# One encoder step on one core: the preparation of a mixer tile eight ticks earlier in the written order

## The chip, the cores and the metric

The kernel runs on one core of a Trainium2 chip. The metric is the device time of one execution in microseconds. A core has TensorE (PE, with its weight loads shown as PEld), VectorE (DVE), ScalarE (ACT), GpSimd (POOL) and SyncE (SP); each takes its own list of instructions in order, and semaphores tie the lists together.

## The reference

One inference step of one layer for 1024 prompt frames of a new stream and 64 sample frames of a running one (d_model 1024):

```python
h = rms_norm(x, ln1); proj = h @ w_in
ao = band_attention(rms_norm(aq), rms_norm(ak), av, rel_bias)   # 8 heads x 64, own chunk and 8 before
do = gated_delta(conv(dqkv), dz, db, da, state)                 # 4 heads x 128, chunked WY form
x = x + concat(rms_norm(ao), do) @ w_out
x = x + peer(rms_norm(x, ln2))                                  # 128^2 single-neuron experts, top 16 of 8 heads
```

The gated DeltaNet computes, per chunk, with kk = k k^T, decay from the cumulated log gates and beta from a sigmoid: A = strict_lower(beta kk decay), T = (I + A)^-1, u = T (beta v), w = T (beta e^gc k), v_new = u - w S, o = (q e^gc) S + (q k^T decay) v_new, and S is decayed and takes k_dec^T v_new. The chunk's inverse and the state S make a chain from chunk to chunk. The attention of a head is softmax(q k^T / 8 + bias) v over the band.

## The kernel before, in words

Four stages follow each other: the projection in, the **mixer** (line 1854, `mix_tiles`), the projection out with the routing of the tokens, and the experts. Only the mixer is touched. It works on 9 tiles of 128 rows: 8 of the prompt, one of the sample. A tile has three programs, each written once per engine as a generator that yields a time in **ticks** ahead of its instructions:

- `front(t)`: the preparation. The gates (eb1, beta, g), their cumulated sums as a column and broadcast over rows (gcol, grow, brow), RMS norm of the attention's q and k (sq, ssq, qkn) and their transposes (qT, kT), L2 norm of the DeltaNet's q and k (csq, normq, normk; ScalarE's lnq, lnk and two exponentials make csq the row scale), qkd (both scaled), k and v transposed, kbn, kd, vb, and the matrices AT (from kk) and QK (from qk). All its matmuls go through one PSUM bank, `Zb`, in turn.
- `core(t)`: the inverse by six levels, each w (matmuls), W (mask on VectorE), t and z (matmuls), T and Z (subtractions on VectorE); before them A (transposes) and Z0, Z, T0, T; after them wT, vn, o, ds with ScalarE's copies of wT, vn and o in between, the new state S, and the gated norm.
- `attend(t)`: eight heads, each sc (scores), sm (bias and maximum, VectorE), exp (ScalarE), pt (transposes), ptc (their copy, on ScalarE but for head 3, on VectorE), pv. A tile of the prompt sees itself and up to four tiles before it: 1, 2, 3, 4, then 5 blocks of keys.

`run_tiles` (line 1949) puts the programs of all tiles on one axis: `core(t)` starts at tick 38t, `attend(t)` ten ticks before it, `front(t + 1)` at 38t, and `front(0)` at -38. `interleave` (line 1835) then takes, again and again, the program with the lowest tick and writes its next instructions, so ticks set only the order on each engine, not a time. SyncE's list is written apart, in its own order: the loads of the next tile's front, the store of the tile before, the stores of keys. Between the programs the semaphores of `Steps` carry the data; the buffers from front to core exist twice, for even and odd tiles.

Around one core before, TensorE's list reads (a stroke marks the next tile's attention, f the next tile's front): A, pv1, w1, sc3, pt2, t1 z1, pv2, sc4, w2, pt3, f gcol, pv3, t2 z2, f grow, sc5, pt4, w3, f brow, pv4, t3 z3, sc6, pt5, w4, pv5, t4 z4, sc7, pt6, w5, pv6, f qT, t5 z5, f kT, pt7, w6, f normq, pv7, z6, f normk, wT, sc0', vn, f k, o ds, f v, sc1', pt0', f kk, pv0', f qk, sc2', pt1'. VectorE has sm7, W5, f qkn in level 5, and from Z6 on: f qkd, qg, sm0', f kbn kd, f vb, oss, sm1', f AT, S, the gated norm, f QK, sm2', and the start of the next core. ScalarE has, about the end of the core: f lnk and the exponentials, wT, exp0', vn, o, ptc0', exp1'.

Of the kernel before, what the change touches and what calls it, by code (L numbers as in the profile page):

```python
# [1834 lines left out]
def interleave(*programs):  # L1835

    heads = [[next(p), n, p] for n, p in enumerate(programs)]
    while heads:
        head = min(heads, key=lambda h: (h[0], h[1]))  # L1840
        try:
            head[0] = next(head[2])
        except StopIteration:
            heads.remove(head)
# [1 line left out]

KV_RING = BAND_TILES + 1
ON_DVE_PTC = 3
TILE_TICKS, HEADS_LEAD = 38, 10

(EB, EB1, BETA, APRE, AABS, AMAX, AEXP, ASP, SPL, G, GCOL, GLG, EGC, EKD, BNEG, KSC, OSS, OLN, ORS) = range(19)

# [1 line left out]
def mix_tiles(nc, I, proj, conv_out, cat_tile, outs, cs, bias, head_gain, tails, dn_small, setup):  # L1854
# [8 lines left out]
    with ExitStack() as ctx:  # L1863
# [85 lines left out]
        def run_tiles(front, core, attend):  # L1949
            def at(start, program):  # L1950
                for tick in program:
                    yield start + tick
            programs = [at(-TILE_TICKS, front(0))]
            for t in range(NT):
                programs += [at(t * TILE_TICKS, core(t)), at(t * TILE_TICKS - HEADS_LEAD, attend(t))]
                if t + 1 < NT:
                    programs.append(at(t * TILE_TICKS, front(t + 1)))
            interleave(*programs)

        @block.sync  # L1960
# [66 lines left out]
        def _(act):  # L2027
# [74 lines left out]
            def attend(t):  # L2102
# [31 lines left out]
                step(aa, "cat0", cat[:, t % 2, 0:AT_W], ao[:, :], ACT.Copy, scale=stat[:, 2:3])  # L2134
            nc.scalar.preload_act_table_set("natural_log_exp_and_others")
            run_tiles(front, core, attend)

        @block.vector
        def _(dve):
# [134 lines left out]
            def attend(t):  # L2274
                slots, at = band(t)
                nk = len(slots) * P
                for h in range(H_AT):
# [7 lines left out]
                    if h >= 2:  # L2285
# [11 lines left out]
                                   inv[:, :].unsqueeze(2).to_broadcast([P, H_AT, DH]), ALU.mult))  # L2297

            run_tiles(front, core, attend)

        @block.tensor
        def _(pe):
# [105 lines left out]
            def attend(t):  # L2408
# [16 lines left out]
                for h in range(H_AT + 2):  # L2425
# [19 lines left out]
                    if 1 <= h <= H_AT:  # L2445
# [8 lines left out]
                        done(ap_, f"pt{h - 1}", last)  # L2454

            run_tiles(front, core, attend)

# [106 lines left out]
```

## Time and profile before

| | us |
|---|---|
| median of 3 runs (lowest, highest) | 3599.68 (3599.15, 3609.57) |
| the profiled execution: time, span | 3593.25, 3591.4 |
| TensorE busy over the span | 3182.1 (89%) |
| VectorE, ScalarE, GpSimd busy | 2518.2, 1164.2, 1805.7 |
| the mixer, from the first core's A to the last tile's output | about 465 to 994 |

### The profile page before, as it was taken

Reading aid. Unit: us, or ns where it says so; the run is one execution under the profiler, and the core shown is the slowest. Engines: PE = TensorE matmul, PEld = TensorE weight load, DVE = VectorE, ACT = ScalarE, POOL = GpSimd, SP = SyncE. Lnnn points to the kernel's source line nnn. Section 1 sums busy time; section 2 is a strip of 40 time slices with the busy share of each in tenths; the row PEclk is TensorE's granted clock in tenths of the full one; section 3 lists DMA queues with packets and bytes.
Section 4 is the critical chain, followed back from the end, with each engine's and each line's share of the span. In section 5 each row is a group of like instructions: output and inputs, shape, how many; then the busy total and the mean of one; then the engine's idle time right before and its main releaser. Section 6 shows DMA issues by size and latency. Waiting matters only on the chain. (4 is left out here: it accounts for less than half of the span.)

```text
span 3591.4 us, 47481 instructions
## 1 busy us (share of the span) xinstructions
PE 3182.1 (89%) x17246; PEld 2479.5 (69%) x17246; DVE 2518.2 (70%) x5566; ACT 1164.2 (32%) x2343; POOL 1805.7 (50%) x1351
## 2 busy tenths in 40 slices
PE   5999778899979898395999998999999999999998
PEld 4999667888857777384666666666666666666665
DVE  3106556666533999995777777778877787778786
ACT  3213234343322111394333322333333333333322
POOL 1000000000000354395888888888888878888884
PEclk9999889999989988697999999999999999999999
DMA  5232211111052000098999999999999999999997
GB/s 146 91 102 81 92 47 45 39 51 35 14 189 86 27 24 18 26 273 282 413 415 417 395 396 414 413 416 414 416 415 418 412 408 412 412 412 418 411 415 299
DMA packets 320403, 916.55 MB, mean 255 GB/s; under 512 B 29345, under 2 KB 127753, under 8 KB 303681
## 3 DMA queue, kind: packets, MB, share of 16 engines
q0 software_dynamic: 167952, 612.36, 42.8%
q1 hardware_dynamic: 152240, 301.46, 23.1%
q8 instruction: 123, 2.02, 0.2%
q14 instruction: 88, 0.71, 0.1%
HBM read 846.49 MB, written 68.41 MB: 255 GB/s over the span
## 5 line engine op out<-in xcount | busy, mean ns | idle before, releaser
L1465 POOL DMA_INDIRECT ex_row_u<-in_u_rows,picked x570 | 768.2, 1348 | 188.8 <-issue 171.9
L1471 POOL DMA_INDIRECT ex_row_v<-in_v_rows,picked x576 | 755.1, 1311 | 197.7 <-issue 173.1
L1539 DVE CUSTOM_DVE_ANT_0 ex_row_u<-ex_row_u,ex_h2n 128x1024 f32<-128x1024 f32 x576 | 704.0, 1223 | 111.6 <-DMA ex_row_u<-in_u_rows,picked 110.7
L1652 PE MATMUL ex_psum_v<-ex_a_hi,ex_v_hi 128*128 128x512 f32 x1024 | 429.6, 420 | 71.0 <-DVE ex_y L1585 67.5
L1636 PE MATMUL ex_psum_u<-h2d_hi,ex_u_hi 128*128 128x512 f32 x1024 | 409.0, 399 | 5.2 <-PEq L1157 5.2
L1652 PE MATMUL ex_psum_v<-ex_a_hi,ex_v_lo 128*128 128x512 f32 x1024 | 404.0, 395 | 0.0
L1652 PE MATMUL ex_psum_v<-ex_a_lo,ex_v_hi 128*128 128x512 f32 x1024 | 402.5, 393 | 0.0
L1636 PE MATMUL ex_psum_u<-h2d_lo,ex_u_hi 128*128 128x512 f32 x1024 | 400.8, 391 | 0.0
L1636 PE MATMUL ex_psum_u<-h2d_hi,ex_u_lo 128*128 128x512 f32 x1024 | 400.1, 391 | 0.0
L1652 PEld LDWEIGHTS ex_psum_v<-ex_a_hi,ex_v_hi 128*128 128x128 f32 x1024 | 193.5, 189 | 240.6 <-DVE ex_y L1585 137.8
L1585 DVE TENSOR_TENSOR ex_y<-ex_y,ex_psum_v 128x512 f32<-128x512 f32 x504 | 334.5, 679 | 20.8 <-PE ex_psum_v L1652 20.3
L1612 PE MATMUL ex_psum_g<-ex_row_v,ex_mask 128*32 128x512 f32 x2304 | 284.6, 612 | 70.6 <-DMA ex_row_v<-in_v_rows,picked 69.2
L1502 ACT ACTIVATE ex_v_hi<-ex_v_raw 128x2048 fp32r<-128x2048 f32 x64 | 122.6, 1915 | 674.9 <-PE ex_psum_v L1652 674.9
L718 POOL DMA_DIRECT2D rt_w_raw<-in_wq x2 | 1.1, 539 | 574.4 <-POOLq L1863 574.4
L1636 PEld LDWEIGHTS ex_psum_u<-h2d_hi,ex_u_hi 128*128 128x128 f32 x1024 | 192.7, 188 | 104.4 <-issue 62.4
L1569 DVE TENSOR_TENSOR ex_act_f<-ex_act_f,ex_gate 128x512 f32<-128x512 f32 x128 | 88.7, 693 | 215.0 <-ACT ex_act_f L1510 193.1
L1652 PEld LDWEIGHTS ex_psum_v<-ex_a_hi,ex_v_lo 128*128 128x128 f32 x1024 | 193.3, 189 | 44.7
L1636 PEld LDWEIGHTS ex_psum_u<-h2d_hi,ex_u_lo 128*128 128x128 f32 x1024 | 192.8, 188 | 41.9
L1636 PEld LDWEIGHTS ex_psum_u<-h2d_lo,ex_u_hi 128*128 128x128 f32 x1024 | 193.0, 188 | 38.2
L1652 PEld LDWEIGHTS ex_psum_v<-ex_a_lo,ex_v_hi 128*128 128x128 f32 x1024 | 194.3, 190 | 33.9
L1510 ACT ACTIVATE ex_act_f<-ex_psum_u 128x512 f32<-128x512 f32 x128 | 76.4, 597 | 435.5 <-PE ex_psum_u L1636 435.5
L1612 PEld LDWEIGHTS ex_psum_g<-ex_row_v,ex_mask 128*32 128x32 f32 x2304 | 63.4, 110 | 210.5 <-issue 208.2
(363 smaller groups left out, 5885.4 us busy)
## 6 DMA issues: line engine op xcount, KB each, us to landing
ex_u_raw<-in_u SPq DMA_DIRECT2D x64, 1024.0 KB, 7.8
ex_v_raw<-in_v SPq DMA_DIRECT2D x64, 1024.0 KB
gates<-gt_out SPq DMA_DIRECT2D x8, 4096.0 KB, 16.6
ex_gate<-gates SPq DMA_DIRECT2D x64, 512.0 KB, 6.7
ex_row_u<-in_u_rows,picked POOLq DMA_INDIRECT x576, 11.9
ex_row_v<-in_v_rows,picked POOLq DMA_INDIRECT x576, 11.5
proj<-pj_out SPq DMA_DIRECT2D x36, 206.0 KB, 2.5
rt_w_raw<-in_wq SPq DMA_DIRECT2D x14, 512.0 KB, 3.5
```

What stands on the lines that cost most here:

```text
L718: pool.dma_start(self.w_raw[:, p, :, :], self.wq[p]).then_inc(self.w_first, 16)
L1465: nc.gpsimd.indirect_dma_start(row_u[:, f % UR, :], None, u_rows, bass.IndirectOffsetOnAxis(eid[:, f:f + 1], 0)).then_inc(u_row[f % UR], 16)
L1471: nc.gpsimd.indirect_dma_start(row_v[:, f % VR, :], None, v_rows, bass.IndirectOffsetOnAxis(eid[:, f:f + 1], 0)).then_inc(v_row[f % VR], 16)
L1502: nc.scalar.activation(v_hi[:, :, :], v_raw[:, :, :], ACT.Copy).then_inc(v_high, 1)
L1510: nc.scalar.activation(act_f[:, i % 2, :], psum_u[:, i % 2, :], ACT.Gelu).then_inc(active, 1)
L1539: nc.vector.tensor_tensor_reduce(row_u[:, f % UR, :], row_u[:, f % UR, :], h2n[:, n % 2, :], 1.0, 0.0, ALU.mult, ALU.add, dots[:, k % DR, ...
L1569: nc.vector.tensor_tensor(by_block, by_block, gate[:, :, j, :], ALU.mult).then_inc(gated, 1)
L1585: ins = nc.vector.tensor_tensor(y[:, d, :], y[:, d, :], psum_v[:, i % VB, :], ALU.add)
L1612: last = nc.tensor.matmul(psum_g[VQ * q:VQ * (q + 1), half, :], mask[:, k % MR, q, :], row_v[:, (4 * k + q) % VR, half * 512:(half + 1) * ...
L1636: last = nc.tensor.matmul(psum_u[:, i % 2, :], a[:, j, k, :], b[:, k, :], start=(m == 0), stop=(m == 3 * KD - 1))
L1652: last = nc.tensor.matmul(psum_v[:, i % VB, :], a[:, j, d * P:(d + 1) * P], b[:, (s - 1) % 2, j, :], start=(m == 0), stop=(m == 3 * JG - 1))
```

## The change

The constant `FRONT_LEAD = 8` is new, and each front starts that many ticks earlier on the axis, on TensorE, VectorE and ScalarE alike. No instruction is added or removed, and SyncE's list is as it was.

```diff
-TILE_TICKS, HEADS_LEAD = 38, 10
+TILE_TICKS, HEADS_LEAD, FRONT_LEAD = 38, 10, 8
...
-            programs = [at(-TILE_TICKS, front(0))]
+            programs = [at(-TILE_TICKS - FRONT_LEAD, front(0))]
             for t in range(NT):
                 programs += [at(t * TILE_TICKS, core(t)), at(t * TILE_TICKS - HEADS_LEAD, attend(t))]
                 if t + 1 < NT:
-                    programs.append(at(t * TILE_TICKS, front(t + 1)))
+                    programs.append(at(t * TILE_TICKS - FRONT_LEAD, front(t + 1)))
```

TensorE's list around a core, from the ticks: A, f gcol, pv1, w1, f grow, sc3, pt2, f brow, t1 z1, pv2, sc4, w2, pt3, pv3, t2 z2, sc5, pt4, w3, pv4, f qT, t3 z3, f kT, sc6, pt5, w4, f normq, pv5, t4 z4, f normk, sc7, pt6, w5, pv6, t5 z5, f k, pt7, w6, f v, pv7, z6, f kk, wT, f qk, sc0', vn, o ds, sc1', pt0', pv0', sc2', pt1'. VectorE has f qkn in level 3, then: T4 Z4, sm7, f qkd, f qg, W5, T5 Z5, f kbn, f kd, W6, f vb, the attention's output, Z6, f AT, f QK, sm0', the rates of the front after, oss, sm1', S, the gated norm, sm2'. ScalarE's lnk and exponentials stand ahead of ptc6 and exp7, and the copy of wT follows the attention's norm. Front 0 ends at tick -8.8, after attention 0 has its first tick at -10, but ahead of its sc0 at -9.

## Rows read from the trace of the kernel before

**Rows 1.** Table of stretches, tiles 2, 4, 6, 7: stretch, length, busy by engine, PEclk, DMA.

```profile
577.60:634.70 57.10, 49.19 (x375) 44.50 (x374) 38.21 (x95) 22.53 (x52) 0.00 (x0) 0.97 0.15 43
693.40:754.50 61.10, 55.46 (x445) 50.93 (x444) 40.30 (x95) 25.33 (x52) 0.00 (x0) 1.00 0.16 44
...
815.50:876.50 61.00, 55.35 (x444) 50.83 (x443) 40.19 (x95) 25.32 (x52) 0.00 (x0) 1.00 0.13 38
876.50:940.70 64.20, 58.55 (x444) 53.82 (x443) 40.22 (x96) 25.32 (x52) 0.00 (x0) 0.95 0.07 20
```

**Rows 2.** TensorE's waits, 640 to 940 us: for whom, total us, times, longest.

```profile
PE mx_bank L2400 <- ACT mx_vn L2029: 7.4, 5, 1.5
PE mx_bank L2393 <- ACT mx_wT L2029: 5.3, 5, 1.1
```

**Rows 3.** Timeline, sc4 to t2 of tile 5: start, length, engine, line, operands.

```profile
763.77 1.19 PEld L2442 LDWEIGHTS mx_bank<-mx_kT,mx_qT 64*128 64x128 f32 x10
...
765.08 0.97 PEld L2310 LDWEIGHTS mx_bank<-mx_T,mx_AT 128*128 128x128 f32 x8
...
765.97 0.58 PEld L2453 LDWEIGHTS mx_bank<-mx_consts,mx_prob 128*128 128x128 f32 x5
...
766.52 0.30 PEld L2318 LDWEIGHTS mx_bank<-mx_small,mx_consts 128*128 128x128 f32 x2
...
766.83 0.82 DVE L2282 COPY mx_probT<-mx_bank 128x640 f32<-128x640 f32 x1 [3.32 <-PE mx_bank L2453]
...
769.23 0.97 PEld L2310 LDWEIGHTS mx_bank<-mx_W,mx_Z 128*128 128x128 f32 x8 [0.33 <-DVE mx_W L2248]
```

**Rows 4.** Timeline, normq to o of tile 5.

```profile
793.76 0.30 PEld L2344 LDWEIGHTS mx_bank<-mx_csq,mx_consts 128*128 128x128 f32 x2
...
794.93 0.69 ACT L2029 ACTIVATE mx_csq<-mx_bank,mx_consts 128x512 f32<-128x512 f32 x1 [1.11 <-PE mx_bank L2344]
...
798.73 0.67 ACT L2029 ACTIVATE mx_csq<-mx_bank,mx_consts 128x512 f32<-128x512 f32 x1
...
800.70 1.22 DVE L2214 TENSOR_TENSOR mx_qkd<-mx_cy,mx_csq 128x1024 f32<-128x1024 f32 x1 [3.08 <-ACT mx_csq L2029]
801.20 0.30 PEld L2393 LDWEIGHTS mx_bank<-mx_vb,mx_Z 128*128 128x128 f32 x2 [1.25 <-ACT mx_wT L2029]
...
801.96 0.69 DVE L2215 TENSOR_TENSOR mx_qg<-mx_qkd,mx_qg 128x512 f32<-128x512 f32 x1
...
803.73 1.13 DVE L2219 TENSOR_SCALAR mx_kbn<-mx_bank,mx_small 128x128 f32<-128x128 f32 x4
...
804.44 0.57 ACT L2029 ACTIVATE mx_vn<-mx_bank 128x512 f32<-128x512 f32 x1
804.77 1.12 DVE L2222 TENSOR_SCALAR mx_kd<-mx_bank,mx_small 128x128 f32<-128x128 f32 x4
805.13 0.30 PEld L2400 LDWEIGHTS mx_bank<-mx_S,mx_qg 128*128 128x128 f32 x2 [1.68 <-DVE mx_kbn L2219]
```

**Rows 5.** Timeline, kk and pv0 to w1 of tile 6.

```profile
810.25 0.97 PEld L2310 LDWEIGHTS mx_bank<-mx_qkd 128*128 128x128 f32 x8
...
810.56 0.70 ACT L2029 ACTIVATE mx_probT<-mx_bank 128x640 f32<-128x640 f32 x1 [2.08 <-PE mx_bank L2453]
...
811.37 1.19 PEld L2433 LDWEIGHTS mx_bank<-mx_vh,mx_probT 128*128 128x128 f32 x10 [0.15 <-issue]
...
818.86 0.97 PEld L2310 LDWEIGHTS mx_bank<-mx_T,mx_AT 128*128 128x128 f32 x8 [1.22 <-DVE mx_T L2244]
```

**Rows 6.** Timeline, end of front 0: sc2 of tile 0 and Z0.

```profile
464.52 0.79 PE L2442 MATMUL mx_bank<-mx_kT,mx_qT 64*128 64x128 f32 x2
...
465.76 0.68 DVE L2240 TENSOR_TENSOR mx_W<-mx_AT,mx_consts 128x512 f32<-128x512 f32 x1
```

**Rows 7.** Timeline, a tile's load of pj and its first use.

```profile
790.06 0.38 SPq L1966 DMA_DIRECT2D mx_pj<-proj  x1
...
817.10 0.19 ACT L2029 ACTIVATE mx_small<-mx_pj 128x4 f32<-128x4 f32 x1
```

## The prediction

> **What bounds the kernel now.** I read the table of stretches first, cut at the starts of the tiles' cores (TensorE's transposes of line 2369). The mixer's core and attention run from 465.5 to 994 us; after it stand the projection out, the routing and the experts, which the change does not touch, so whatever the mixer gains or loses goes to the end of the kernel whole. In the steady tiles (4 to 6) a period of 61.0 us holds 55.35 us of busy TensorE, 40.2 of VectorE, 25.3 of ScalarE [rows 1]: TensorE is the dense engine, and 5.65 us per tile is all that any new order could win. Period 7 holds the same work in 64.2 us; its granted clock is 0.95 where the steady ones have 1.00, so one fall to the lower level costs about 3.2 us.
>
> The list of TensorE's waits says what these pauses are, over five tiles: `o` waits for ScalarE's copy of vn (7.4 us, 1.48 a tile), vn for the copy of wT (5.3, 1.06 a tile) [rows 2]. The timeline of one tile shows more: pv3 waits for the one probability copy that VectorE makes (the copy starts at 766.83, t2 follows at 769.23), w1 for T (1.22 us) [rows 3, 5]. The kernel is a set of strict queues: each engine takes instructions in order of tick, so a pause is set by what stands before it as much as by what it needs.
>
> **The change, part by part.** All 9 fronts move 8 ticks back on the lists of TensorE, VectorE and ScalarE. Nothing is added or removed: the 55.35 us of TensorE work stay. What changes is which independent work lies in which hole. Before, the front's late steps (k, v, kk, qk) lay beside wT, vn, o and the first heads; now they lie in levels 5 and 6 of the inverse, and its early steps (the rates, gcol) lie around the start of a core. I go through the tile and compare each pause.
>
> *Waits that go.* (a) vn on wT: ScalarE made the front's lnk, exp and rs (798.73 to 800.7) before it could copy wT, and TensorE stood until 801.20 [rows 4]. With these three at ticks 17 to 19 the copy follows wT at once, under qk and sc0: -1.06. (b) o on vn: a copy starts 0.31 us after the loads of its matmuls end (pt0's end at 810.25, where kk's begin, and the copy starts at 810.56 [rows 5]), and o goes 0.69 us after the copy's start (804.44 to 805.13 [rows 4]), so 1.0 us is the floor now that exp0 is early enough to be out of its way; against 1.48: -0.5. (c) gcol (0.3 us, 766.52 [rows 3]) now fills a part of w1's wait: -0.28.
>
> *Waits that come.* (d) gcol is gone from before pv3, which still waits for the same VectorE copy: +0.28. (e) pv0 of the next tile: the copy starts 0.31 us after its transposes and pv0 can go 0.81 us after that (810.56 to 811.37 [rows 5]). That hole of 1.12 us held kk (0.97) and 0.15 us of idle; kk is gone: +0.95. (f) Level 5: VectorE's new order is sm7, qkd, qg, W5. Count from nk's start. lnk starts 1.17 us later (793.76 to 794.93 is the same pair for nq), qkd 1.97 after lnk (798.73 to 800.70); qkd and qg take 1.22 and 0.69 [rows 4], then W5 0.7 (a pass of qg's size): t5 can start at 5.8 us. TensorE has nk (0.95), sc7 (1.31), pt6 (0.55), w5 (0.89) and pv6 (1.2) to do in between, the lengths being distances of starts, or a group's own load time [rows 3 to 5]: 4.9 us. So +0.9, where before W5 had only qkn0 ahead and t5 did not wait. (g) Level 6: kbn and kd (2.16 us from 803.73 to the end of kd [rows 4]) begin when Z5 is through, and w6 starts at that same moment; v needs kd, because both use the one bank of the front, and TensorE has only w6 (0.9) before it: +1.25. Before, o and ds stood there and covered it. (h) wT no longer has nk in front and waits for Z6: +0.1.
>
> Sum of a steady tile: -1.06 -0.5 -0.28 +0.28 +0.95 +0.9 +1.25 +0.1 = +1.6 us. Two moved groups carried an issue gap of 0.15 us each that the rows put beside such switches (811.37 [rows 5]); they may go with them: I take +1.3. Ends: with (d) to (h) all hidden, a tile wins 1.84; with (f) at the whole of qkd and qg (1.9) and (g) at the whole of kbn and kd (2.2) it loses 3.6. I stay near the middle because each term is a difference of starts in one tile that repeats exactly (61.0 to 61.1 us three times [rows 1]).
>
> *The first four tiles.* They see 1 to 4 blocks of keys, so the attention groups that cover (f) are shorter. Tile 2 has 57.1 us with 49.2 busy [rows 1]. At three blocks of five, sc7, pt6 and pv6 (3.06 us) shrink by 1.2 us; up to all of that is added to (f), at least nothing: I take half, +0.6, so +1.9 each.
>
> *The start.* Front 0 ran beside attention 0: sc0 and sc1 of tile 0 lay between its steps, and sc2 started at 464.52, Z0 at 465.76 [rows 6]. Now front 0 ends (its chain does not get shorter, it is alone) before sc0 is allowed to go, so from 464.52 on sc0, sc1, pt0, pv0, sc2, pt1 run in a row, each pair across VectorE and ScalarE, with the rates of front 1 between sm0 and sm1. sc2 to Z0 is 1.24 us for one head; two more heads, and the round trip of the rates (before, eb1 to the last of them after T), give some 4 us: +4.0, between 2.5 (the two heads alone) and 5.
>
> *The end.* Tile 8's period has no front in either kernel: 0. SyncE's list is not moved. The load of pj was issued at 790.06 and first used at 817.10 [rows 7]; 27 us of slack against the 13 us that 8 of 38 ticks are: no load becomes late, and this one is issued earlier itself, as qkn0 frees pj earlier. The key store waits for qkn and leaves earlier too: 0.
>
> Total: periods 0 to 3, 4 x 1.9 = 7.6; periods 4 to 7, 4 x 1.3 = 5.2; start 4.0: +16.8, which I round to +16. The profiled execution took 3593.25 us (span 3591.4), so that execution would take 3609. The median of the runs is 3599.68, 6.4 us more, and against it I say **3616**.
>
> **A rule weighed.** The rows show VectorE idle 3.08 us a tile before qkd, for ScalarE, and TensorE waiting behind that for wT and vn [rows 4, 2]. The Trainium skill ("Perfetto Trace Analysis", Optimization Strategy) says to find the gaps on the dense engine and make the dependency behind them start sooner. The change does just that, and by the rule the 2.54 us a tile of rows 2 would be won. By the rows those two win 1.56, and the same early start takes the cover from three other places.
>
> **The rivals.**
> 1. *The tail wins (faster).* vn and o stop waiting, since ScalarE comes to their copies at once, and (e), (f), (g) stay hidden, because TensorE still has heads to run there. Place: wT to o; price: both waits of rows 2 whole, -2.54 a tile, eight tiles, -20, plus the start's 4: -16, 3584. It decides from the point where t5 and v start without a pause. For it: these are the two longest waits of the stretch. Against: the lengths in (f) and (g) leave 0.9 and 1.25 us uncovered. (It is also what the rule weighed above would give.)
> 2. *An even trade.* (f) and (g) come out at half (-1.1), so a steady tile is +0.2 and an early one +0.8: 4.0 in eight, plus the start's 4: +8, 3608. For it: sums of small differences; against: the first tiles have less cover.
> 3. *The clock falls oftener.* The pauses gather in fewer and longer holes; tiles 4 to 6, which kept 1.00, then fall as tile 7 did, 3.2 us each [rows 1]: +16 +10 on 3600, 3626. For it: tile 7 fell with the same pauses as tile 6, so the edge is near; against: three tiles in a row held. The Trainium skill ("TensorE: Matmul & The Clock Gate", HAM oscillation) makes repeated pauses between bursts the cause of such falls, and tile 7 is what agrees here.
> 4. *It does not do what it says.* If the front waited for a load, its ticks would mean nothing; the slack [rows 7] excludes that.
>
> **How the numbers follow.** Forecast 0.50, clock 0.12, even trade 0.25, tail wins 0.13. A measurement of this kernel tells about 0.3% (10.8 us) from no change. The forecast's own range is 3606 to 3626 (1 us a tile either way, the start 2 either way); about four fifths of it lies above 3610.5, which with the clock rival and a little of the even trade gives slower 0.58; same 0.30 (the rest of the forecast, the even trade, some of the tail case); faster 0.12. To leave out two in ten the range goes from 3596, past the even trade, to 3631, past the clock.
>
> **What would show it.** Distance of A to A in tiles 4 to 6: 62.3 for 61.0. TensorE's waits: vn on wT gone, o on vn near 1.0; new ones at v for kd (1.2), at t5 for W5 (0.9), pv0 at 1.1; VectorE's idle before qkd shorter than 3.1. A of tile 0 some 4 us later. It is wrong if t5 or v starts without a pause, or if the steady period is below 61.

## The result: 31 us slower, and the profile after

| | before, us | after, us |
|---|---|---|
| median (runs) | 3607.68 (7) | 3638.55 (7) |
| ratio, 95% interval | | 1.0091 (1.0067 to 1.0116) |
| the changed kernel, a later set of 7 runs | 3609.5 (22) | 3629.91, 1.007 (1.0048 to 1.0092) |
| profiled execution: time, span | 3593.25, 3591.4 | 3655.3, 3653.5 |
| its mixer, first Z0 to last cat1 | 527.97 | 556.19 |

The forecast was +16 us with a range to 3631; the sign was right, the size half, and 3638.55 lies outside the range. The profiled execution was the slowest of its seven. The first view is the table of stretches of the changed kernel, now cut at Z0 of each tile's core (line 2240): length, busy time by engine, granted clock (the number ahead of the last two). These are tiles 2 and 4 to 8 of its first profile, the counterpart of [rows 1].

```profile
589.96:648.24 58.28, 49.38 (x372) 44.33 (x371) 38.22 (x96) 22.50 (x52) 0.00 (x0) 0.97 0.14 42
...
711.31:777.91 66.60, 61.47 (x449) 56.78 (x448) 40.59 (x96) 25.88 (x53) 0.00 (x0) 0.91 0.12 32
777.91:842.56 64.65, 58.22 (x440) 53.29 (x439) 40.58 (x95) 25.28 (x52) 0.00 (x0) 0.95 0.16 45
842.56:906.84 64.28, 59.15 (x449) 54.55 (x447) 40.50 (x96) 25.76 (x53) 0.00 (x0) 0.94 0.11 33
906.84:970.78 63.94, 57.51 (x440) 52.64 (x439) 39.47 (x88) 24.69 (x49) 0.00 (x0) 0.96 0.08 25
970.78:1026.19 55.41, 49.03 (x340) 45.60 (x338) 23.15 (x46) 14.05 (x29) 0.00 (x0) 0.86 0.02 9
```

Each of tiles 4 to 7 has a fall of the clock now (0.91 to 0.96), where before only tile 7 of these had one. To see the order alone, the distance of one instruction to its like in the next tile is taken where the clock held in between (it was 1.00 from the first to the second of these). The timeline of TensorE has sc0 of tile 7 and of tile 8 here:

```profile
893.31 1.38 PE L2442 MATMUL mx_bank<-mx_kT,mx_qT 64*128 64x128 f32 x10
...
955.41 1.16 PE L2442 MATMUL mx_bank<-mx_past_kT,mx_qT 64*128 64x128 f32 x8
```

62.10 us, against 61.0 before: the order costs a steady tile 1.1 us (forecast 1.3). The list of TensorE's waits, 640 to 960 us, is the counterpart of [rows 2]:

```profile
PE mx_bank L2310 <- DVE mx_W L2248: 5.1, 10, 1.0
PE mx_bank L2433 <- ACT mx_probT L2029: 4.8, 7, 0.9
PE mx_bank L2400 <- ACT mx_vn L2029: 4.7, 6, 0.8
PE mx_bank L2354 <- DVE mx_kd L2222: 4.6, 5, 0.9
PE mx_bank L2433 <- DVE mx_probT L2282: 4.4, 5, 0.9
```

vn's wait for wT is gone; t and z now wait for W, pv0 for its copy, v for kd. Line by line, in the timeline of tile 5 (TensorE, then VectorE's part of level 5; counterpart of [rows 4, 5]):

```profile
817.74 1.16 PE L2310 MATMUL mx_bank<-mx_W,mx_Z 128*128 128x128 f32 x8 [0.75 <-DVE mx_W L2248]
822.64 0.66 PE L2354 MATMUL mx_bank<-mx_consts,mx_cy 128*128 128x128 f32 x4 [0.91 <-DVE mx_kd L2222]
829.38 0.49 PE L2393 MATMUL mx_bank<-mx_vb,mx_Z 128*128 128x128 f32 x2
832.22 0.46 PE L2400 MATMUL mx_bank<-mx_S,mx_qg 128*128 128x128 f32 x2 [0.78 <-ACT mx_vn L2029]
838.02 1.30 PE L2433 MATMUL mx_bank<-mx_vh,mx_probT 128*128 128x64 f32 x10 [0.89 <-ACT mx_probT L2029]
...
815.15 1.22 DVE L2214 TENSOR_TENSOR mx_qkd<-mx_cy,mx_csq 128x1024 f32<-128x1024 f32 x1
816.40 0.69 DVE L2215 TENSOR_TENSOR mx_qg<-mx_qkd,mx_qg 128x512 f32<-128x512 f32 x1
817.01 0.68 DVE L2248 TENSOR_TENSOR mx_W<-mx_bank,mx_consts 128x512 f32<-128x512 f32 x1
```

qkd has no idle before it any more, and vn (829.38) starts without a wait, which is what the change gives. W5 (817.01) stands behind qkd and qg, so t5 waits 0.75 us; v waits 0.91 for kd, pv0 0.89 for its copy.

The start: QK of tile 0 stood at 464.63 before and its Z0 at 465.76 [rows 6]; below, that QK first, then both in the changed kernel:

```profile
464.63 0.69 DVE L2235 TENSOR_TENSOR mx_QK<-mx_bank,mx_dec 128x512 f32<-128x512 f32 x1 [2.17 <-PE mx_bank L2310]
```

```profile
464.79 0.69 DVE L2235 TENSOR_TENSOR mx_QK<-mx_bank,mx_dec 128x512 f32<-128x512 f32 x1 [2.17 <-PE mx_bank L2310]
470.00 0.68 DVE L2240 TENSOR_TENSOR mx_W<-mx_AT,mx_consts 128x512 f32<-128x512 f32 x1
```

So front 0 ends when it did, and Z0 stands 5.2 us behind QK where it stood 1.1: 4.1 us later.

For the clock's part I add, over the stretches from Z0 to Z0, length x (1 - clock) x 2: the time at 1.2 GHz. It is 37.6 us before and 86.7 after. (After the mixer this execution took 2627.3 us, the one before 2597.7, but two later profiles of the changed kernel 2608.4 and 2605.0, and one of the kernel before 2611.4: that part varies by 14 to 22 us from one execution of the same kernel to the next, so the 30 us between the first two are not put down to the change.)

### The profile page after: what moved, and what is told of

It reads as the page before. It is cut to its first block and busy times, and to the rows that moved or that the text cites. A ratio compares the mean times of both kernels' runs of the same rounds, so it can differ in the third digit from the quotient of the medians.

```text
span 3653.5 us, 47473 instructions
## 1 busy us (share of the span) xinstructions
PE 3219.6 (88%) x17246; PEld 2508.3 (69%) x17246; DVE 2520.8 (69%) x5566; ACT 1166.0 (32%) x2343; POOL 1832.4 (50%) x1351
## 5 line engine op out<-in xcount | busy, mean ns | idle before, releaser
L1471 POOL DMA_INDIRECT ex_row_v<-in_v_rows,picked x576 | 788.3, 1369 | 199.7 <-issue 172.5
```

The costliest lines, as they stand in the source:

```text
L1471: nc.gpsimd.indirect_dma_start(row_v[:, f % VR, :], None, v_rows, bass.IndirectOffsetOnAxis(eid[:, f:f + 1], 0)).then_inc(v_row[f % VR], 16)
```

## The experiments

Theory 1: new pauses cost some 13 us by themselves, and because of them the clock falls oftener, which costs the rest. Theory 2: the falls were chance, or the loss lies behind the mixer.

**Both kernels profiled again** (no edit).

> The changed kernel profiled once more. Theory 1 (new pauses cost some 1.1 us in a steady tile, and the granted clock falls oftener because of them): a steady tile without a fall again takes 62.1 us, the mixer from the first Z0 to the last cat1 again some 555 us against 527, with most of the 88 us at the low clock, perhaps at other tiles. Theory 2 (the falls of the first profile were chance, and the loss lies in the experts): the mixer takes about 540 us, with as few falls as before (39 us at the low clock).

> The kernel before profiled once more. Theory 1: again 61.0 us for a steady tile, some 39 us at the low clock in the mixer, and the mixer within 5 us of 527. Theory 2: the low time varies from one execution to the next as much as it differed between the kernels, 30 to 90 us.

In its two profiles the kernel before repeats itself: 527.0 us from Z0 to cat1, 36.3 at the low clock, its falls in the same tiles. The changed kernel took 543.1 with 51.1, and a third profile, below, 550.0 with 74.9. Tile 7 of the kernel before, then tiles 5 to 7 of the changed one's second profile:

```profile
878.07:942.28 64.21, 58.55 (x444) 53.83 (x442) 40.24 (x97) 25.32 (x53) 0.00 (x0) 0.95 0.06 18
```

```profile
776.59:838.70 62.11, 55.66 (x445) 50.96 (x443) 40.61 (x95) 25.51 (x53) 0.00 (x0) 1.00 0.15 44
838.70:902.39 63.69, 57.25 (x445) 52.43 (x444) 40.54 (x96) 25.53 (x53) 0.00 (x0) 0.97 0.13 36
902.39:964.50 62.11, 55.66 (x444) 50.87 (x442) 39.49 (x87) 24.91 (x50) 0.00 (x0) 1.00 0.07 20
```

Each of tiles 4 to 7 is 62.11 us or that plus a fall. So the pauses are fixed, while the falls vary from execution to execution, but in three profiles were never as few as before. Theory 1 holds in kind; its 555 us with 88 at the low clock missed, and by the length alone 543.1 is nearer to theory 2's 540. The 62.11 us are what theory 2 has no place for.

> The changed kernel a third time, timed beside the others. Its two profiles so far have a mixer (first Z0 to last cat1) of 556.2 us with 87 us at the low clock, and of 543.1 with 51. If the falls vary from one execution to the next while the pauses do not, the clean tiles are 62.1 us again, the mixer lies near 0.38 us for each microsecond at the low clock above some 523, and the time between 3625 and 3645. If the first profile was the exception, the median is near 3627.

3629.91 us, 1.007 (1.0048 to 1.0092). Its mixer, 550.0 us, is what 0.38 us for each of 74.9 at the low clock above 523 gives (551.5); its low time lies between those of the first two profiles.

**Spare work in the pauses.** The transposes write a bank that nothing reads then; their results are not used. In short:

```diff
+            def spare(bank, n):
+                for _ in range(n):
+                    tr(bank[:, 0:P], ident, ident)
...
+                    if s == 1:
+                        spare(Y, 8)
                     on(pe, cd, t, "T" if s == 1 else f"Z{s - 1}")
...
+                        if h == 2 and t >= 1:
+                            spare(Zb, 7)
                         on(pe, ad if h - 2 == ON_DVE_PTC else aa, t, f"ptc{h - 2}")
...
+                spare(X, 6)
                 on(pe, ca, t, "vn")
```

and likewise at v, t5, qT and pv3 (in the kernel before: at w1, o, vn, qT and pv3), 5 to 8 at a place (up to 10 in the kernel before).

> The changed kernel with spare transposes (6 to 8 of 0.11 us, into a bank that nothing reads then) put on TensorE ahead of seven of its waits in each tile: w1 for T, t5 for W5, o for vn, v for kd, qT for qkn, pv0 and pv3 for their copies. They compute nothing that is used and end about when the wait ends. Theory 1: the falls of the clock go (mixer's low time from 88 to below 40 us, but for the first 10 to 20 us after front 0), the steady tile stays near 62.1 to 62.5, and the kernel gains 15 us or more on the changed kernel, to some 3620 us. Theory 2: the time stays within 5 us of the changed kernel, whatever the clock shows.

> The kernel before with the same spare transposes ahead of its own five waits (w1, o, vn, qT, pv3). Theory 1: its falls go too (tiles 0 to 2, 7 and 8), which is worth some 0.4 us for each of 39 us at the low clock, about -10 to -15 us, unless the spare work delays what follows it by as much. Theory 2: no change within 5 us.

The changed kernel, filled, took 3613.01 us, 1.0004 (0.9988 to 1.002): nearly all of its loss against the kernel before is gone. The kernel before, filled, took 3600.19, 0.9962 (0.9939 to 0.9985): it beats both. Tile 5 of the first, tiles 5 and 7 of the second:

```profile
762.62:824.60 61.98, 60.76 (x491) 55.59 (x490) 40.61 (x95) 25.52 (x53) 0.00 (x0) 1.00 0.15 44
```

```profile
754.97:815.94 60.97, 59.67 (x481) 54.58 (x479) 40.24 (x95) 25.34 (x53) 0.00 (x0) 1.00 0.16 44
...
876.91:937.88 60.97, 59.67 (x481) 54.57 (x479) 40.26 (x96) 25.33 (x53) 0.00 (x0) 1.00 0.06 20
```

The spare work delays nothing (61.98 for 62.10), and the fall in tile 7 [rows 1] is gone; those of tiles 0 to 2 are fewer, not gone. The pair also prices the low clock: before, Z0 to cat1 is 8.7 us longer with 23 us more of it (0.38 each), after, 31.2 us with 80 (0.39). Taken down to no low clock at 0.38, the kernels have 513.8 and 522.4 us: the order costs 8.6 us there and 4.1 at the start, 12.7 in all. The medians of the two filled kernels, 12.8 us apart, say the same. Theory 2 falls.

**Which pauses make the clock fall.**

> The changed kernel with spare transposes at three of the seven waits alone: o for vn, pv0 for its copy, w1 for T, all between vn and w1, the 15 us around a core's start. Theory 1a (the falls are decided where these three pauses stand close together): the falls go as with all seven filled, steady tiles at 62.0 us with a granted clock of 1.00, about 3613 us. Theory 1b (any pause counts alike): half of the gain, about 3625. Theory 1c (the pauses inside the inverse decide): near the changed kernel, 3635.

> The changed kernel with spare transposes at the other four waits: pv3, qT, t5 and v, inside the inverse. Theory 1a: the falls at the cores' starts stay, 3630 us or more. Theory 1b: about 3625. Theory 1c: about 3613.

With o, pv0 and w1 filled, 3610.59 us, 1.0012 (0.9989 to 1.0034); with the four inside the inverse filled, 3625.55, 1.0046 (1.0026 to 1.0066). Tiles 1 and 5 of the first, tile 6 of the second:

```profile
532.53:592.44 59.91, 51.21 (x349) 45.89 (x348) 36.93 (x96) 21.21 (x52) 0.00 (x0) 0.89 0.14 40
...
772.25:834.29 62.04, 57.98 (x465) 53.09 (x464) 40.59 (x95) 25.51 (x53) 0.00 (x0) 1.00 0.15 44
```

```profile
839.74:905.35 65.61, 63.22 (x469) 58.28 (x468) 40.53 (x97) 25.52 (x52) 0.00 (x0) 0.92 0.13 37
```

By the profiles the falls of tiles 4 to 7 hang on the pauses around the core's start (theory 1a): none with these three filled, all four with the four others filled, though busy time is then 63.2 of 65.6 us in tile 6. By the times the split is less clean: 3625.55 is theory 1b's figure, not the 3630 or more of 1a. Whether the four give anything back is not shown, since a changed kernel without spare work in any steady tile, in the section on the start, also took only 1.0042. Tiles 0 and 1 still fall in the first kernel (0.88 and 0.89) and held better with all seven filled (0.97 each): there the inverse seems to have its share.

> The changed kernel with spare transposes (8 of 0.11 us) at one wait alone, pv0 for its copy, where kk stood before the change. Theory 1a': of the pauses between vn and w1 this new one decides the falls, since o's and w1's pauses stood there before and the clock mostly held: steady tiles at 62.1 us and 1.00, about 3613 us as with three filled. Theory 1b': the clock needs all three pauses filled; then most falls stay and the time is 3622 to 3635.

> The changed kernel with spare transposes (8) at w1's wait for T alone, the last of the three pauses around the core's start. If this pause decides the falls (the falls of all profiles begin within a few us of it), tiles 4 to 7 hold 1.00 at 62.05 us as with three filled, and the time is 3611 to 3618. If it takes the whole group of pauses, falls stay in at least two of these tiles, and the time is 3620 or more.

> The changed kernel with spare transposes at pv0 and at w1, o for vn left as it is. If two of the three are enough, tiles 4 to 7 hold 1.00 and the time is 3611 to 3618; if o's pause has its part too, some falls stay, and the time lies between that and 3627.

3626.62 us (1.0043; 1.0025 to 1.0062), 3618.66 (1.0025; 1.0002 to 1.0048) and 3610.66 (1.0011; 0.999 to 1.0032). Tiles 4 and 6 with pv0 alone, tiles 4 and 5 with pv0 and w1, and tiles 4 to 6 with w1 alone:

```profile
707.56:771.36 63.80, 58.06 (x453) 53.42 (x452) 40.62 (x95) 25.51 (x53) 0.00 (x0) 0.97 0.15 42
833.53:897.29 63.76, 58.02 (x453) 53.31 (x451) 40.54 (x96) 25.51 (x53) 0.00 (x0) 0.97 0.13 36
```

```profile
703.85:767.54 63.69, 58.92 (x461) 54.08 (x460) 40.60 (x95) 25.52 (x53) 0.00 (x0) 0.97 0.15 42
767.54:829.66 62.12, 57.34 (x461) 52.60 (x460) 40.61 (x96) 25.51 (x53) 0.00 (x0) 1.00 0.15 44
```

```profile
704.60:769.21 64.61, 59.38 (x456) 54.91 (x456) 40.61 (x96) 25.76 (x53) 0.00 (x0) 0.95 0.15 42
769.21:832.97 63.76, 58.10 (x453) 53.20 (x452) 40.60 (x95) 25.49 (x53) 0.00 (x0) 0.97 0.14 42
832.97:895.14 62.17, 56.51 (x453) 51.73 (x452) 40.53 (x97) 25.52 (x53) 0.00 (x0) 1.00 0.13 37
```

No single pause decides. Of tiles 4 to 7, two still fall with pv0 filled (4 and 6), three with w1 (4, 5 and 7), two with both (4 and 6), none with three. These are single profiles, and the unfilled kernel's second one had two falls as well, so the times say more: w1 and pv0 together give as much (1.0011) as three (1.0012), w1 alone a good part (1.0025), and pv0 alone (1.0043) no more than a kernel without spare work has shown (1.0042). The theory that the new pause at pv0 does it alone falls; that o's pause is needed is not shown. With w1 filled, the falls of tiles 5 and 7 begin some 16 us behind Z0, inside the inverse, so not every fall begins beside w1's pause, as was expected there.

**The start.**

```diff
-                programs += [..., at(t * TILE_TICKS - HEADS_LEAD, attend(t))]
+                programs += [..., at(t * TILE_TICKS - HEADS_LEAD - (0 if t else FRONT_LEAD), attend(t))]
```

> The changed kernel with the attention of tile 0 eight ticks earlier too, so that its heads lie between the steps of front 0 as they did before. If the start's 4 us are the heads that now run after front 0, the time from QK of tile 0 to its Z0 falls by 4 us and so does the whole; if the chain of front 0 or a load sets the start, nothing moves. The later tiles do not change under either.

A miss: 3635.52 us (1.0088; 1.0054 to 1.0122), and Z0 came 6.1 us after QK. The edit also put later heads of tile 0 ahead of its core, so it could not isolate the start. The next moves only ticks below 8.6:

```diff
+            def first_heads(program):
+                for tick in program:
+                    yield tick - HEADS_LEAD - (FRONT_LEAD if tick < 8.6 else 0)
```

> The changed kernel with only the first two heads of tile 0's attention (ticks below 8.6) eight ticks earlier, which gives back the order of the kernel before around the end of front 0. If the start's 4 us are those heads, Z0 of tile 0 follows QK of tile 0 after 1.2 us again instead of 5.2, and the whole gains 3 to 5 us; if not, it stays at 5 us. The falls of the later tiles stay under both.

VectorE's QK of tile 0, the first of front 1's rates, sm2 and Z0 in it:

```profile
467.66 0.69 DVE L2239 TENSOR_TENSOR mx_QK<-mx_bank,mx_dec 128x512 f32<-128x512 f32 x1 [2.17 <-PE mx_bank L2314]
468.27 0.16 DVE L2165 TENSOR_SCALAR mx_small<-mx_small 128x4 f32<-128x4 f32 x1
...
470.07 0.29 DVE L2291 CUSTOM_DVE_ANT_0 mx_prob<-mx_bank,band_bias 128x128 f32<-128x128 f32 x1
470.48 0.68 DVE L2244 TENSOR_TENSOR mx_W<-mx_AT,mx_consts 128x512 f32<-128x512 f32 x1
```

2.8 us instead of 5.2: the two heads are 2.4 of the 4.1 us. The rates of front 1 stand between QK and sm2 in this timeline, from 468.27 to 470.07; these 1.8 us, which stood behind T before, are about the rest, though no run takes them away alone. Its time, 3627.85 (1.0042; 1.0024 to 1.0059), mixes this with the falls, which varied.

**Cover given back by order.**

```diff
-                yield 28.6
+                yield 27.9
                 on(dve, fa, t, "rs")
...
-                    yield 24.3 + 2 * n
+                    yield 24.3 + 1.1 * n
...
-                yield 32.3
+                yield 33.6
                 on(pe, fd, t, "kd")
```

and the attention's output at 37.3 and its norm at 39.2 instead of 35.9 and 36.1.

> The changed kernel with the cover of two new pauses given back by order alone: normk ahead of pv5's successor t4 (tick 17.4), qkd and qg ahead of sm7, v after pv7, and the attention's output after Z6 with its norm after wT's copy. If the working of the prediction holds, t5 no longer waits for W5 (0.75 us), v no longer for kd (0.9), and about half of the latter comes back at wT: a steady tile of about 60.9 us at the full clock for 62.1. Theory 1 (the clock follows the pauses) adds that the falls get fewer, so a gain of 10 to 20 us on the changed kernel; theory 2 only the 8 us of the order.

3623.88 us, 1.0066 (1.0036 to 1.0095), which is not told from the changed kernel's 1.007. Its clean tile is 62.02 us, not 60.9. TensorE's new wait in that tile:

```profile
PE mx_bank L2344 <- ACT mx_csq L2029: 0.9, 1, 0.9
```

t5 and v no longer stand for W5 and kd, as worked out, but normk, moved ahead of t4, now waits 0.9 us for lnq. One cover was paid with another. The three pauses at the core's start were left alone, and three of tiles 4 to 7 still fell (0.95 each).

**Half the lead** (`FRONT_LEAD = 4`).

> The lead halved to 4 ticks. kk then stands between vn and o and qk behind ds, so the stretch around the core's start keeps these two groups; k and v stand in level 6 and after wT. Theory 1 (work taken out of that stretch lets the clock fall): no or few falls in tiles 4 to 7, a steady tile between 60 and 61.5 us, and the kernel within 6 us of the one before, 3600 to 3613. Theory 2 (the loss grows with the lead, whatever stands where): half of the 31 us, about 3622.

Both theories missed: 3673.8 us, 1.0167 (1.0137 to 1.0198), slower than either end. Tile 6, then VectorE (the first of the rates) and TensorE (w1) at its start:

```profile
868.17:939.94 71.77, 65.55 (x444) 59.81 (x443) 40.63 (x97) 25.60 (x52) 0.00 (x0) 0.83 0.11 32
```

```profile
863.12 0.17 DVE L2161 TENSOR_SCALAR mx_small<-mx_small 128x4 f32<-128x4 f32 x1 [1.74 <-ACT mx_small L2029]
...
871.08 2.08 PE L2310 MATMUL mx_bank<-mx_T,mx_AT 128*128 128x128 f32 x8 [2.32 <-DVE mx_T L2244]
```

At this lead the rates of the next front fall at tick 35.2, between oss and S. VectorE stands 1.74 us for ScalarE there with S, the norm, sm2, Z0 and T queued behind it, so w1's pause grows to 2.3 us, and the clock of the tile is 0.83. This chain is read from the timeline; no run moves the rates alone. The low clock, 150 us, carries most of the loss: 0.38 x (150 - 38) is 43 us.

## Why the prediction was wrong

- *Steady tile, +1.3:* measured +1.1. The waits that went and came were the ones named: vn on wT 0 (as said), o on vn 0.78 (said 1.0), pv0 0.89 (1.1), t5 0.75 (0.9), v 0.91 (1.25). That the sum came so near is partly luck: w1's wait stayed at 1.1 us, where gcol was to take 0.28 of it, pv3's grew by 0.1 and not 0.28, and all the waits of TensorE's list in tile 5 are 5.8 us before and 6.5 in the second profile, +0.7. The other 0.4 us stand in no wait of that list.
- *Start, +4.0:* measured 4.1.
- *First four tiles, +1.9 each:* all of the order is 12.7 us, less 4.1 and 4 x 1.1 leaves 4.2, about 1.05 each if all of it falls to them. This term was too large.
- *The sum, +16.8:* the order alone, by the filled pair, cost 12.7. The step that failed is that the sum was taken for the whole: it has no term for the clock. "5.65 us per tile is all that any new order could win" counts TensorE's pauses as lost time only, and rival 3 (the clock), which put three more falls on top of the sum, had 0.12, since "three tiles in a row held". The falls measured in three profiles are 51, 75 and 87 us at the low clock for 37 before, at 0.38 us each 5 to 19 us, on top of the order's 12.7: 18 to 32 us, where the two sets of runs show 0.70% and 0.91% (25 and 33 us; their medians differ by 20 and 31). So the forecast's sum and rival 3 came true together: 3626, moved to the base of the seven runs, is 3634.
- *"Tile 7 fell with the same pauses as tile 6, so the edge is near"* was the row that should have carried more weight. From vn to w1 TensorE's busy time, the first number after the length, is 14.75 of 17.66 us ahead of tile 6 of the kernel before, and 12.05 of 15.02 ahead of tiles 5 and 6 in the second profile of the changed one, since k, v, kk and qk had left it:

```profile
801.20:818.86 17.66, 14.75 (x119) 13.49 (x119) 14.32 (x37) 6.22 (x14) 0.00 (x0) 1.00 0.14 45
```

```profile
764.49:779.51 15.02, 12.05 (x96) 11.02 (x97) 9.90 (x29) 6.75 (x16) 0.00 (x0) 1.00 0.17 53
826.60:841.62 15.02, 12.05 (x97) 11.03 (x97) 9.90 (x29) 6.76 (x16) 0.00 (x0) 1.00 0.17 53
```

  Behind the first of the two equal stretches tile 5 held 1.00; right behind the second the clock fell. In the kernel before, too, tile 7 fell behind a stretch like that of tile 6, which held (14.74 of 17.68 us). So the pauses make falls frequent, but do not settle each one. The Trainium skill ("TensorE: Matmul & The Clock Gate", A second HAM failure mode: psum-queue depth-cycling) tells of a kernel whose TensorE idled briefly between groups of matmuls so often that its clock went to and fro; the filled kernels agree: spare transposes that shorten nothing bring 31 us back against the first profile of the changed kernel, 18 and 25 against the others. The pauses of the section that the prediction names, HAM oscillation, are long waits for DMA, while no wait of the changed kernel is over 1.1 us in a steady tile at the full clock.
- *Rival 1 (the tail wins)* failed where it was said to be decided: t5 and v do wait.
- The base moved too: the median of the first three runs before was 3599.68, of seven 3607.68, which is 8 of the 22 us between 3616 and the measured time.

What stays open: which of two equal stretches a fall follows, and why; whether o's pause adds to those at pv0 and w1; and why the falls of the changed kernel differ between three profiles while those of the kernel before agree in two.

## What to carry to other kernels

Work moved in a written order uncovers the waits that it covered: before moving it, list for each place it leaves what waits there, and for each place it enters what then stands behind it on a strict queue. On TensorE a pause has a second price, the clock, and it can exceed the pause itself; where short pauses stand close together, fill them, with spare matmuls if there is nothing better. That paid on the kernel before as well: 0.9962 of its time (0.9939 to 0.9985).

## What the runs showed of the hardware

Falls of the granted clock came though no wait of TensorE in a steady tile of the changed kernel at the full clock was longer than 1.1 us: in the second profile the fall of tile 6 came behind 15.02 us in which it was busy for 12.05, and behind an equal stretch ahead of tile 5 there was none. A microsecond at 1.2 GHz cost 0.38 us on the mean of a mixer (single tiles lie on both sides: 3.2 us for 6.4 at the low clock in tile 7 before, 2.2 for 7.7 in tile 6 after). Why it is not one figure was not tested. Spare transposes of about 0.11 us ahead of a wait lengthened no steady tile (61.98 and 60.97 us for 62.10 and 61.0).
